# Up-projections in groups of four blocks: prompt tokens as products of 512 columns, sample tokens stationary with the weights moving

### What does this kernel compute?

```python
def causal_conv(x, state, w, b=None):
    width, t = w.shape[0], x.shape[1]
    xp = jnp.concatenate([state.astype(x.dtype), x], axis=1)
    y = xp[:, 0:t] * w[0]
    for i in range(1, width):
        y = y + xp[:, i:i + t] * w[i]
    if b is not None:
        y = y + b
    return y, xp[:, xp.shape[1] - (width - 1):]

def conv_ffn(x, state, w_up, conv_w, conv_b, w_down):
    h, state_new = causal_conv(x @ w_up, state, conv_w, conv_b)   # w_up (1024, 5632), conv width 3
    y = jax.nn.gelu(h[..., :D_FF], approximate=True) * h[..., D_FF:]
    return y @ w_down, state_new                                   # w_down (2816, 1024)

# in run_trunk, for each of the two layers:
    f, fc_new = conv_ffn(rms_norm(h, norm_ffn_pre[l]), ffn_conv0[l], ffn_w_up[l],
                         ffn_conv_w[l], ffn_conv_b[l], ffn_w_down[l])
    h = h + rms_norm(f, norm_ffn_post[l])
```

### Which lines change?

The first two units of a layer stay as they were. Then come ten groups of four units and a last pair. In a group the prompt's columns are taken as one product of 512 columns for each chunk and part (96 products, four banks of PSUM). For the samples, the 64 columns of hi and the 64 of lo lie side by side as one stationary block (`x_both`), and the four units' weights move, 512 columns at a time, hi and lo (16 products, one bank): the result has sample tokens along the partitions. ScalarE copies it to SBUF, TensorE turns it back in four transposes, and VectorE adds the two halves and does the samples' norm factor and taps for four units together, one group later. Weights come as half-pairs (two units by four chunks) in two pairs of buffers, one of which lies in space that is taken from elsewhere in SBUF. The rows split ahead for the down projection go from six to four, and the remaining ones are split in three portions around the last samples' convolution. GpSimd's state copies follow the same grouping (not shown).

```diff
+QUADS = (2 * FF - 4) // 4
...
-        AHEAD = 6
+        AHEAD = 4
...
+        wide_end = nc.alloc_sbuf_tensor_at("wide_end", [P, 2, 2, SLOT], F32R, offset=at + 4 * (ARENA - 2 * SLOT))
+        x_both = nc.alloc_sbuf_tensor_at("x_both", [P, KD, 2 * NS], F32R, offset=at + 4 * (XN + 2) * NT)
+        PAIR = (wide_end, wparts)
+        PAIR_RAW = (ring[:, :, :], membuf[:, 2 * SLOT:4 * SLOT].rearrange("p (k n) -> p k n", k=2))
+        moved = sqone[:, 0:4 * P]
+        both = sqsum[:, 0:4 * NS].rearrange("p (u b t) -> p u b t", u=4, b=DEC_B)
+        acc4 = sqsum[:, 4 * NS:8 * NS].rearrange("p (u n) -> p u n", u=4)
+        raw4 = sqtwo[:, 0:4 * DEC_B * 10].rearrange("p (u b n) -> p u b n", u=4, b=DEC_B)
+        gate4 = sqtwo[:, 4 * DEC_B * 10:4 * DEC_B * 10 + 2 * NS].rearrange("p (u n) -> p u n", u=2)
...
+        def act_hi_pair(act, name, i, n, h):
+
+            k, turn_ = n % 2, 16 * (QUADS + 1) * (name == "up1") + 16 * ((n - 2 - 2 * h) // 4 + 1)
+            act.wait_ge(pair_full[h][k], 16 * i + turn_)
+            nc.scalar.activation(PAIR[h][:, 0, k, :], PAIR_RAW[h][:, k, :], ACT.Copy).then_inc(hi_ready, 1)
+
+        def dve_lo_pair(dve, name, i, n, h):
+
+            k = n % 2
+            dve.wait_ge(hi_ready, 4 * i + (SPLIT0[name] + n + 1))
+            nc.vector.tensor_tensor(PAIR[h][:, 1, k, :], PAIR_RAW[h][:, k, :], PAIR[h][:, 0, k, :].bitcast(F32),
+                                    ALU.subtract).then_inc(lo_ready, 1)
+
+        def pe_sample_turn(pe, i, g0, blocks):
+
+            pe.wait_ge(s_moved, i + (g0 + 2))
+            pe.wait_ge(s_raw, i + (g0 + 1))
+            for b in range(blocks):
+                last = nc.tensor.transpose(PB[:, 5, b * P:(b + 1) * P], moved[:, b * P:(b + 1) * P], ident)
+            last.then_inc(s_turned, 1)
+
+        def pe_prompt(pe, name, W, k, b, c0, bank_, first, last_):
+
+            _, xh, xl = PLACE[name]
+            for c in range(c0, c0 + 4):
+                w = lambda part: W[:, part, k, b * 4 * P + (c - c0) * P:b * 4 * P + (c - c0 + 1) * P]
+                for part, x in ((0, xh), (0, xl), (1, xh)):
+                    last = nc.tensor.matmul(PB[:, bank_, :], w(part), x[:, c, 0:SEQ], start=first and c == c0 and part == 0 and x is xh,
+                                            stop=last_ and c == c0 + 3 and part == 1)
+            return last
+
+        def pe_samples(pe, moving, c0, cols, first, last_):
+
+            for c in range(c0, c0 + 4):
+                for part in range(2):
+                    last = nc.tensor.matmul(PB[:, 4, 0:cols].rearrange("p (b n) -> p b n", n=P),
+                                            x_both[:, c, :], moving(part, c - c0),
+                                            start=first and c == c0 and part == 0, stop=last_ and c == c0 + 3 and part == 1)
+            return last
+
+        def pe_wide(pe, name, i, g0, peeled=False):
+
+            u0, s0 = UNIT0[name], SPLIT0[name]
+            for h in range(2):
+                W = PAIR[h]
+                for k in range(2):
+                    pe.wait_ge(lo_ready, 4 * i + (s0 + 2 + 2 * h + k + 1))
+                    for b in range(2):
+                        n = 2 + 2 * k + b
+                        if h == 0:
+                            pe.wait_ge(evacuated, u0 + 2 if peeled else 4 * i + (u0 + n - 3))
+                        last = pe_prompt(pe, name, W, k, b, 4 * h, n - 2, h == 0, h == 1)
+                        if h:
+                            last.then_inc(unit_done, 1)
+                    if h == 0 and k == 0 and not peeled:
+                        pe_sample_turn(pe, i, g0 - 1, 4)
+                if h == 0:
+                    if peeled:
+                        pe.wait_ge(rstd_ready, stat[PRE[name]])
+                        pe.wait_ge(xs_hi, g0 // (QUADS + 1) + 1)
+                        pe.wait_ge(xs_lo, g0 // (QUADS + 1) + 1)
+                    pe.wait_ge(s_moved, i + (g0 + 1))
+                blocks_ = lambda part: W[:, part, :, :].rearrange("p k (b n) -> p (k b) n", b=2)
+                pe_samples(pe, lambda part, c: blocks_(part)[:, :, c * P:(c + 1) * P], 4 * h, 4 * P,
+                           h == 0, h == 1).then_inc(pair_free, 1)
+
+        def pe_wide_end(pe, name, g0):
+
+            u0, s0 = UNIT0[name], SPLIT0[name]
+            W = PAIR[0]
+            for h in range(2):
+                pe.wait_ge(lo_ready, s0 + 2 * FF - 1 + h)
+                for b in range(2):
+                    if h == 0:
+                        pe.wait_ge(evacuated, u0 + 2 * FF - 5 + b)
+                    last = pe_prompt(pe, name, W, h, b, 4 * h, b, h == 0, h == 1)
+                    if h:
+                        last.then_inc(unit_done, 1)
+                if h == 0:
+                    pe_sample_turn(pe, 0, g0 + QUADS - 1, 4)
+                blocks_ = lambda part: W[:, part, h, :].rearrange("p (b n) -> p b n", b=2)
+                last = pe_samples(pe, lambda part, c: blocks_(part)[:, :, c * P:(c + 1) * P], 4 * h, 2 * P,
+                                  h == 0, h == 1)
+            last.then_inc(pair_free, 1)
+            pe_sample_turn(pe, 0, g0 + QUADS, 2)
...
+            def unit(i, n):
+                k = n % 2
+                act.wait_ge(evacuated, 4 * i + (u0 + n + 1))
+                act.wait_ge(y_ready, 2 * i + (n // 2 + cb // 2 + 1))
+                nc.scalar.activation(acc[:, k, 0:SEQ], rawp[:, k, 0:SEQ], ACT.Copy,
+                                     scale=unit_scalar(wts, i, n, 0)).then_inc(tapped, 1)
+
+            def gelu(i, n):
+                act.wait_ge(conv_done, 4 * i + (cb + n + 3))
+                nc.scalar.activation(gate[:, 0:SEQ], acc[:, 0, 0:SEQ], ACT.Gelu_apprx_tanh,
+                                     bias=unit_scalar(wts, i, n, FF_TAPS)).then_inc(gated, 2)
+
...
+            def move(i, freed, g, cols):
+                act.wait_ge(pair_free, freed)
+                act.wait_ge(s_turned, i + (g + 1))
+                nc.scalar.activation(moved[:, 0:cols], PB[:, 4, 0:cols], ACT.Copy).then_inc(s_moved, 1)
+
+            def frame(i, samples):
                 for k in range(2):
-                    act_hi(act, name, i, k, 2)
-                    act.wait_ge(evacuated, 2 * i + (u0 + k + 1))
-                    act.wait_ge(pads_ready, 2 * i + (cb + k + 1))
-                    act.wait_ge(y_ready, i + (cb // 2 + 1))
-                    w = scalar_of(wts, 2 * i + k, 0)
-                    nc.scalar.activation(acc[:, k, 0:SEQ], rawp[:, k, 0:SEQ], ACT.Copy, scale=w)
-                    nc.scalar.activation(acc[:, k, SEQ:NT].rearrange("p (b t) -> p b t", b=DEC_B), raws[:, k, :, 0:DEC_T],
-                                         ACT.Copy, scale=w).then_inc(tapped, 1)
-                act.wait_ge(conv_done, 2 * i + (cb + 3))
-                nc.scalar.activation(gate, acc[:, 0, :], ACT.Gelu_apprx_tanh,
-                                     bias=scalar_of(wts, 2 * i, FF_TAPS)).then_inc(gated, 2)
-            with act.Fori(0, FF - 1) as i:
-                turn(i)
+                    act_hi_pair(act, name, i, 4 + k, 1)
+                if samples:
+                    sample_taps(i, -2, g0 - 1, 4)
+                    sample_gelu(i, -2, g0 - 1, 4)
+                unit(i, 2)
+                act_hi_pair(act, name, i, 6, 0)
+                unit(i, 3)
+                gelu(i, 2)
+                act_hi_pair(act, name, i, 7, 0)
+                unit(i, 4)
+                unit(i, 5)
+                gelu(i, 4)
+                move(i, 2 * i + (f0 + 2), g0, 4 * P)
...
+            frame(0, False)
+            with act.Fori(1, QUADS) as i:
+                frame(i, True)
             ahead()
-            turn(FF - 1)
-
...
+            dve.wait_ge(xlo, XLO0[name] + 2 * KD)
+            nc.vector.tensor_copy(x_both[:, :, NS:2 * NS], PLACE[name][2][:, :, SEQ:NT].bitcast(F32)).then_inc(xs_lo, 1)
+
...
+            def unit(i, n):
+                k = n % 2
+                dve.wait_ge(unit_done, 4 * i + (u0 + n + 1))
+                dve.wait_ge(tail_kept, 4 * i + (cb + n + 1))
+                nc.vector.tensor_tensor(rawp[:, k, pad:pad + SEQ], PB[:, (n - 2) % 4, :], rstd_in[:, 0:SEQ],
+                                        ALU.mult).then_inc(evacuated, 1)
+                taps(i, n, False)
+
+            def y(i, n, hi):
+                dve.wait_ge(gated, 4 * i + (cb + n + 3))
+                dve.wait_ge(conv_done, 4 * i + (cb + n + 4))
+                nc.vector.scalar_tensor_tensor(out=y_row(i, n // 2, 0, hi), in0=acc[:, 1, 0:hi],
+                                               scalar=unit_scalar(wts, i, n + 1, FF_TAPS),
+                                               in1=gate[:, 0:hi], op0=ALU.add, op1=ALU.mult).then_inc(y_ready, 1)
+
+            def sample_conv(i, n, g, blocks):
+                dve.wait_ge(s_turned, i + (g + 2))
+                halves_ = PB[:, 5, 0:blocks * P].rearrange("p (u e x) -> p u x e", u=blocks, e=2)
```

(97 more changed lines are left out.)

### Where does the old version spend its time?

One profiled execution on the slowest core, in us unless ns is written; L12 is line 12 of the kernel. 1 busy time (PEld: TensorE's weight loads), 2 busy tenths in 40 slices (PEclk: granted clock), 3 DMA queues, 4 the chain that ended last, 5 costly groups with the idle time before them and its releaser, 6 DMA issues. The chain is left out here.

```text
span 1844.9 us, 36986 instructions
## 1 busy us (share of the span) xinstructions
PE 1730.1 (94%) x14094; PEld 1607.7 (87%) x14094; DVE 1013.3 (55%) x1850; ACT 712.2 (39%) x1239; POOL 388.7 (21%) x581
## 2 busy tenths in 40 slices
PE   8999888879799999999999999799899999999997
PEld 6999677768598999999998998465598999999997
DVE  4672455560527676767225433567537767668224
ACT  4332333321546333336225312455536333336222
POOL 1553344432001222221000000343300222221000
PEclk9999999987899999999999999899999999999999
DMA  5222211100522222222222224899721222222222
GB/s 172 70 90 80 72 36 36 36 21 1 194 80 69 80 80 80 87 83 97 91 91 69 80 69 183 271 312 321 246 82 58 80 80 80 88 82 80 89 91 86
DMA packets 78377, 188.68 MB, mean 102 GB/s; under 512 B 9442, under 2 KB 25186, under 8 KB 77906
## 3 DMA queue, kind: packets, MB, share of 16 engines
q1 hardware_dynamic: 71618, 168.38, 27.3%
q0 software_dynamic: 6672, 19.10, 3.1%
HBM read 175.90 MB, written 11.55 MB: 102 GB/s over the span
## 5 line engine op out<-in xcount | busy, mean ns | idle before, releaser
L702 PE MATMUL PB<-parts,wparts 128*128 128x288 f32 x8664 | 1169.2, 297 | 21.6 <-DVE wparts L671 10.5
L702 PEld LDWEIGHTS PB<-parts,wparts 128*128 128x128 f32 x8664 | 1163.4, 190 | 26.0 <-DVE wparts L671 20.8
L661 ACT ACTIVATE wparts<-ring 128x1024 fp32r<-128x1024 f32 x198 | 209.9, 1060 | 682.7 <-PE PB L702 681.9
L671 DVE TENSOR_TENSOR wparts<-ring,wparts 128x1024 fp32r<-128x1024 f32 x174 | 212.9, 1225 | 272.3 <-ACT wparts L661 262.8
L1061 POOL COPY cnew<-arena 128x2 f32 (+1 forms) x106 | 115.0, 1085 | 343.9 <-DVE arena L986 341.1
L998 DVE SCALAR_TENSOR_TENSOR arena<-arena,ffw 128x512 f32<-128x512 f32 x176 | 133.8, 760 | 19.3 <-DVE arena L999 12.5
L983 DVE TENSOR_TENSOR arena<-PB,stats 128x288 f32<-128x288 f32 x88 | 40.3, 458 | 127.9 <-PE PB L702 121.3
L712 PE MATMUL PB<-parts,wparts 128*128 128x288 f32 x648 | 104.7, 310 | 3.9 <-DVE parts L541 3.3
L712 PEld LDWEIGHTS PB<-parts,wparts 128*128 128x128 f32 x648 | 90.9, 188 | 12.9 <-DVE parts L541 7.3
L1256 PE MATMUL PB<-arena 64*64 64x64 f32 x1500 | 61.3, 234 | 18.2 <-DVE arena L1483 14.6
L1256 PEld LDWEIGHTS PB<-arena 64*64 64x64 f32 x1500 | 56.6, 148 | 22.9 <-issue 9.7
(11 more groups left out here) (303 smaller groups left out, 1957.8 us busy)
## 6 DMA issues: line engine op xcount, KB each, us to landing
ring<-in_w SPq DMA_DIRECT2D x198, 512.0 KB, 3.4
arena<-in_kpages SPq DMA_DIRECT2D x64, 256.0 KB, 5.8
arena<-in_vpages SPq DMA_DIRECT2D x64, 256.0 KB, 5.4
arena<-in_kpages POOLq DMA_DIRECT2D x64, 128.0 KB, 2.7
arena<-in_vpages POOLq DMA_DIRECT2D x64, 128.0 KB, 4.9
membuf<-in_w SPq DMA_DIRECT2D x8, 512.0 KB, 5.7
arena<-in_state_dn SPq DMA_DIRECT2D x6, 512.0 KB, 5.2
o_dns_s<-arena SPq DMA_DIRECT2D x6, 512.0 KB, 3.9
```

The source lines that it names most:

```text
L661: nc.scalar.activation(wparts[:, 0, k, :], ring[:, k, :], ACT.Copy).then_inc(hi_ready, 1)
L671: nc.vector.tensor_tensor(wparts[:, 1, k, :], ring[:, k, :], wparts[:, 0, k, :].bitcast(F32), ALU.subtract).then_inc(lo_ready, 1)
L702: last = nc.tensor.matmul(dst(b), wparts[:, part, k, block * P:(block + 1) * P], x[:, row_, b * HALF:(b + 1) * HALF], start=start and part ...
```

### How long did it take before?

| what | us |
|---|---|
| median of 3 runs | 1849.74 (1847.99 to 1849.89) |
| span of the profiled execution | 1844.9 |
| PE busy in it | 1730.1 (94%) |
| DVE busy | 1013.3 (55%) |
| ACT busy | 712.2 (39%) |
| POOL busy | 388.7 (21%) |
| weights, L702, PE products of 288 columns (x8664) | 1169.2 |
| VectorE's lo part of the weights, L671 (x174) | 212.9 |
| ScalarE's hi part of the weights, L661 (x198) | 209.9 |
| taps on VectorE, prompt, L998 (x176) | 133.8 |

### Faster or slower?

Change in run time: +3.2%.

The kernel became slower: 1905.03 us (median of 4 runs, 1902.91 to 1906.17) against 1849.42 in the same comparison, a ratio of 1.0317 with a 95% interval of 1.0288 to 1.0347. The profiled execution has a span of 1904.2 us against 1844.9.

The account below looks back on a forecast made before the run. TensorE was taken to set the pace: 24.5 us of products, 0.5 of transposes and 0.2 of loop and waits make 25.2 us a group, 6 us gained over 20 groups, 1 us a layer given back; 1845 us, between 1826 and 1868.

Parts of the forecast that it names:

- The sum behind the forecast: Up stage: 25.2 us a group, 0.3 less than before, over 20 groups 6 us, less 1 us a layer; 1845 us.
- loop and waits: In each group of four units: 0.2 us added to the products and transposes.
- What bounds the stage: Up stage: TensorE sets the pace, busy for all 50 us of a stretch at a granted clock of 1.00.
- The surplus of a long product: Up-stage groups: 6 ns beyond the columns of a 512-column product, so 112 x 219 = 24.5 us.
- the expected gain: Up-stage groups: 25.2 us, 0.3 less than before, over 20 groups 6 us.
- The group's sum: Group of four units: products 24.5 us, transposes 0.5, loop and waits 0.2, together 25.2 us.
- The strongest rival that I named: Up-stage groups: VectorE's program order becomes the limit, 25.5 to 26.5 us a group, 1870 us at 26.5; slower overall 0.33.
- The stage's ends: Up stage's start and end: first evacuations, fewer chunks split ahead and the last sample convolution cost 1 us a layer.

### Why was the prediction wrong?

The forecast was 1845 us, between 1826 and 1868, with 0.42 on faster; the kernel took 1905. The main cause of the 55.6 us is new waits of TensorE at the joints of the change, not the products: with the copy of the samples' bank put early, the first two units evacuated first, the last two units taken before the late samples, and the last samples' work left out, the kernel took 1856.7 us, 0.39% above the kernel before (0.25 to 0.53%). About 48 of the 55.6 us went with these. Of the 31.0 us by which the first layer's stretch grew, about 13 are ScalarE's late copy (1.5 us in eight groups and in the last pair), 6 the start of the stage, 9 its end, and under 3 the pace of the new products. The sum behind the forecast gave 0.2 us a group to loop and waits and 1 us a layer to the ends.

1. **What bounds the stage: right, before the change.** TensorE set the pace, busy for all of a 50 us stretch at a clock of 1.00. With the change it no longer did so alone: it waited in eight of the first layer's ten groups.

2. **The surplus of a long product: mis-sized.** I gave a product of 512 columns 6 ns beyond its columns, from a full-precision product elsewhere in the kernel. It started every 226.67 ns where 512 columns at 2.4 GHz are 213.33: 13.3 ns more. Products of 288 columns started every 133.3 ns, also 13.3 ns more, and those of 256 columns in the last pair of units every 120 ns, 13.3 ns more again. A constant cost for each product made 112 products a group 25.4 us, not 24.5; that took the expected gain away. With the transposes (0.35 us for four where nothing delays them, 0.5 forecast) a group without waits took 25.85 us against 25.6 us for four units before. The fewer, longer products thus never paid for the 2048 columns more that a group streams. The Trainium skill, page "TensorE: Matmul & The Clock Gate", section "Back-to-back issue gap", gives an isolated product at the upper clock its columns over 2.4 GHz and 2.5 ns more, 215.8 ns for 512; an estimate of the group by that is 24.2 us for the 112. This trace has 226.7 ns for fp32r products that each load their weights, and the measurement decides.

3. **The group's sum left out a wait.** I put loop and waits together at 0.2 us. A group took 27.33 us, since TensorE stood 1.3 us ahead of the transposes for ScalarE's copy of the samples' bank. The bank was complete at about 718.4 us; the copy began at 724.50, because ScalarE's program had it behind two taps, which wait for VectorE's evacuations, and a gelu. Moving that one copy forward brought the group to 25.85 us and the kernel from 1905.0 to 1885.7 us. The Trainium skill, page "PSUM — Partial Sum Buffer", section "Engine vs sequencer instructions", says that ScalarE's queue is strictly first in, first out; the trace agrees, with a copy that started about 6 us after its input was complete.

4. **The strongest rival that I named was near in size and wrong in mechanism.** I feared that VectorE's work in program order would take 25.5 to 26.5 us a group and so set the pace. In the changed kernel VectorE itself waited 2.4 us in each group for TensorE, which leaves 24.9 us, and with the copy put early the group fell to 25.85 us with VectorE's order untouched, and VectorE still waited 0.9 us in it. VectorE's chain mattered because ScalarE's copy hung behind it.

5. **The stage's ends: 1 us a layer forecast, about 15 measured.** That is 3.2 us more ahead of the first group and 2.9 us for the clock behind that wait, 7.0 us more ahead of the down projection and 1.7 us in its first two units. Over two layers it is as much as the wait in the loop. At the start, the first group needs four banks of PSUM that the first two units hold: TensorE waited 5.6 us there, and the clock behind the wait made its first 48 products take 14.0 us where 11.2 suffice at the upper level. Evacuating both units first gave 1897.1 us, 8 us less. At the end, TensorE waited 8.3 us, with a copy that stood behind the last two evacuations, and these behind VectorE's samples of the previous group. Putting the evacuations first moved the wait instead of ending it: the kernel stayed at 1903.5 us, with three new waits for the splits of the down projection's input. What counts there is the work that falls into this place: the samples are done a group late, and so their last portion lies between the splits that the down projection needs. With it left out, the kernel with the other three edits fell from 1869.9 to 1856.7 us. Whether VectorE's or ScalarE's part of it counts, and whether the same work done at another place would give these 13 us back, was not tried.

6. **What stays open.** By the medians 7 us remain, by the spans 9.2 us, and the two stretches are 5.6 and 4.2 us longer than before. In the first layer 2.0 us are the pace of ten groups and 0.6 us that of the last pair; 0.5 us lie at the start, 1.1 us ahead of the down projection, and 1.4 us in its first two units, where 18 rows instead of 16 are split once the up stage is over: on VectorE 12.15 us against 10.78. That was read off the timelines and not isolated; no kernel was run with six rows split ahead. Why an fp32r product costs 13 ns beyond its columns was not tried.

### What carries over to other kernels?

When a change inserts a step between two of the pacing engine's instructions (here a copy and a transpose), price the step by where it stands in the other engine's program, not by its duration: a 0.6 us copy made TensorE wait 1.3 us in most of the groups because it was queued behind taps that did not concern it. Take the surplus per product from products of the same type in the trace before counting on fewer and longer ones. And when work is deferred by one stage, look at the last portion: it lands where the next stage needs the same engine. Reordering it gained nothing beyond the noise here, where VectorE was busy 22 of the 26 us between the last product of the up stage and the down projection's third weight unit.

### What did the runs show of the hardware?

The surplus of a product beyond its columns was 13.3 ns at 256, at 288 and at 512 columns, at a granted clock of 1.00; I had expected it to shrink with length. It was not the same everywhere: in the first layer's down projection the kernel before started its products of 288 columns every 130.0 ns and the changed kernel every 133.3, at the same clock (115.4 against 118.0 us for 876 products). No run shows why.

A wait of 5.6 us was followed by a stretch with the granted clock at 0.60 and 0.71 of full, so its products were at the lower of the two levels for part of it, and that cost as much again (2.9 us) as the part of the wait that the edit removed (2.7 us). A wait of 2.8 us at the same place was followed by a clock of 1.00.
